# Weights of every second one-hot group on ScalarE, stores of the first unit a tile ahead, and the second up tile three chunks behind the first

## The edit

In the experts the rows of the even groups are no longer multiplied by VectorE. ScalarE does it with four scaled copies of 128 elements in place, one for each token (`weigh`), with the weight of a token from a third plane of `chosen` in SBUF, which `choose` now fills too. Odd groups stay on VectorE. `hot_done` becomes two semaphores. ScalarE weighs the first group of a unit at the head of its tile, behind `finish` of the tile before, and every other even group n + 2 behind the copy of group n; so the first group of a tile is weighed in the tile before, ahead of `high_part`. The stores of the first unit are put one tile earlier in SyncE's loop. One semaphore (`dot_gelu`) is merged into another.

In the feed-forward tile 1 runs three chunks behind tile 0, `weight_low(1)` moves one chunk later, all seven additions of squares go behind `weight_low(2)`, and the convolution of the last up tile moves from step 45 to step 46.

```diff
+FIRST_STORE_AFTER = (4, 4, 5, 6, 7, 8, 9, 10)
...
-        chosen = sb("chosen", [P, 2, DENSE])
+        chosen = sb("chosen", [P, 3, DENSE])
...
-                            if t == last + STORE_AFTER[part]:
+                            if t == last + (STORE_AFTER if half else FIRST_STORE_AFTER)[part]:
                                 store_part(half, part)
...
-                    pe.wait_ge(hot_done, n + 1)
+                    if n % 2 == 0:
+                        pe.wait_ge(hot_done_act, PER * (n // 2 + 1))
+                    else:
+                        pe.wait_ge(hot_done_dve, n // 2 + 1)
...
+                def weigh(n):
+
+                    if n % 2:
+                        return
+                    act.wait_ge(hot_equal, n + 1)
+                    for i in range(PER):
+                        token = n * PER + i
+                        nc.scalar.activation(rws[:, n % 2, i, :], rws[:, n % 2, i, :], ACT.Copy, scale=chosen[:, 2, token:token + 1]
+                                             ).then_inc(hot_done_act, 1)
...
-                    nc.scalar.activation(chosen[:, :, dense_of(b)], B[:, 4, 0:2 * P].rearrange("p (a n) -> p a n", a=2), ACT.Copy
+                    nc.scalar.activation(chosen[:, :, dense_of(b)], B[:, 4, 0:3 * P].rearrange("p (a n) -> p a n", a=3), ACT.Copy
...
+                    if groups and groups[0] % GROUPS == 0:
+                        weigh(groups[0])
                     for n in groups[:-1]:
                         copy_out(n)
+                        if (n + 2) % GROUPS > 1:
+                            weigh(n + 2)
                     if t + 2 < TILES:
                         high_part(t + 2)
                     if block_begun(t + 1):
                         choose(block_begun(t + 1))
                     for n in groups[-1:]:
                         copy_out(n)
+                        if (n + 2) % GROUPS > 1:
+                            weigh(n + 2)
                     finish(t)
...
-                                            chosen[:, :, four].unsqueeze(3).to_broadcast(pairs), ALU.is_equal).then_inc(hot_equal, 1)
+                                            chosen[:, 0:2, four].unsqueeze(3).to_broadcast(pairs), ALU.is_equal).then_inc(hot_equal, 1)
+                    if n % 2 == 0:
+                        return
...
-    TOGETHER_AT = 2
+    BEHIND = 3
...
-    TAPS_AT = [min(t + LAG, UP + (t - UP + 4) // 2) for t in range(UP)]
+    TAPS_AT = [min(t + LAG, UP + (t - UP + 4) // 2) for t in range(UP - 1)] + [UP + 2]
...
-                    if c == TOGETHER_AT:
+                    if c == BEHIND:
                         pe.wait_ge(low_done, 2)
-                        for earlier in range(TOGETHER_AT):
-                            up_chunk(1, earlier)
-                    if c >= TOGETHER_AT:
-                        up_chunk(1, c)
+                    if c >= BEHIND:
+                        up_chunk(1, c - BEHIND)
+                for c in range(KD - BEHIND, KD):
+                    up_chunk(1, c)
...
-                    if c == TOGETHER_AT - 1:
+                    if c == BEHIND - 1:
                         weight_low(1)
-                for c in range(1, 4):
-                    add_square(c)
                 weight_low(2)
-                for c in range(4, KD):
+                for c in range(1, KD):
                     add_square(c)
                 weight_low(3)
```

More of the change, by code:

```diff
@@ L1831, in experts_phase @@
     KEYS_PART = KEYS // STORES
-    (scored, scores_out, steps, passed, exp_need, exp_done, turned, chosen_out, hot_equal, hot_done, spread_done, copied,
+    (scored, scores_out, steps, passed, exp_need, exp_done, turned, chosen_out, hot_equal, hot_done_act, hot_done_dve, spread_done, copied,
      u_high, u_low, u_low_tail, u_done, gelu, v_high, v_low, v_done, a_full, a_high, a_low, added,
-     row_index, tables, dotted, dot_gelu, row_weight, v_used, sparse_turned) = k.sems(
-        name, "scored scores_out steps passed exp_need exp_done turned chosen_out hot_equal hot_done spread_done copied "
+     row_index, tables, dotted, row_weight, v_used, sparse_turned) = k.sems(
+        name, "scored scores_out steps passed exp_need exp_done turned chosen_out hot_equal hot_done_act hot_done_dve spread_done copied "
               "u_high u_low u_low_tail u_done gelu v_high v_low v_done a_full a_high a_low added "
-              "row_index tables dotted dot_gelu row_weight v_used sparse_turned")
+              "row_index tables dotted row_weight v_used sparse_turned")
     rows_in = k.sems(name, " ".join(f"rows_in{r}" for r in range(ROW_SLOTS)))
@@ L2089, in _ @@
                 act.wait_ge(dotted, P)
-                nc.scalar.activation(dots[:], dots[:], ACT.Gelu_apprx_tanh).then_inc(dot_gelu, 1)
+                nc.scalar.activation(dots[:], dots[:], ACT.Gelu_apprx_tanh).then_inc(row_weight, 1)
                 for r in range(RING):
@@ L2263, in one_hots @@
                                             token_weights[:, here:here + PER].unsqueeze(2).to_broadcast([P, PER, P]), ALU.mult
-                                            ).then_inc(hot_done, 1)
+                                            ).then_inc(hot_done_dve, 1)
                 route_scores(0)
@@ L2296, in _ @@
                 assert dots_done[0] == P
-                dve.wait_ge(dot_gelu, 1)
+                dve.wait_ge(row_weight, 1)
                 nc.vector.tensor_tensor(dots[:], dots[:], row_w[:], ALU.mult).then_inc(row_weight, 1)
@@ L2321, in add_row @@
                     if first:
-                        dve.wait_ge(row_weight, 1)
+                        dve.wait_ge(row_weight, 2)
                         nc.vector.tensor_scalar(sparse, gathered[r], dots[:, 0:1], None, ALU.mult).then_inc(v_used, 1)
```

## The computation

```python
u = jnp.take(u_tab, idx, axis=0)
act = jax.nn.gelu(jnp.einsum('nhkd,nd->nhk', u, hb))
out = jnp.einsum('nhk,nhkd->nd', w * act, jnp.take(v_tab, idx, axis=0))
```

```python
h = rms_norm(x, ffn_pre_norm[l])
u = causal_depthwise_conv(jnp.einsum('bsd,df->bsf', h, w_up[l]), conv_w[l], conv_b[l])
u_gate, u_val = jnp.split(u, 2, axis=-1)
y = jax.nn.gelu(u_gate, approximate=True) * u_val
y = jnp.einsum('bsf,fd->bsd', y, w_down[l])
```

## Where the time went without the edit

| | |
|---|---|
| median of three runs | 2839.97 us |
| the profiled execution's own time | 2840.36 us |
| its span, first to last instruction | 2838.6 us |
| mean granted TensorE clock | 0.991 of full |
| TensorE matmul busy | 2764.1 us (97%) |
| VectorE busy | 1928.0 us (68%) |
| ScalarE busy | 1031.3 us (36%) |
| GpSimd busy | 610.1 us (21%) |

### Profiler output for the unedited kernel

The page is one execution under the profiler, slowest core; times in us unless marked ns, Lnnn a source line. Parts: engine busy times, 40 slices in busy tenths (PEclk is TensorE's granted clock), DMA queues, the critical chain, the costliest instruction groups (busy, mean ns, idle before and its releaser), DMA issues. The chain is left out here.

```text
span 2838.6 us, 42880 instructions
## 1 busy us (share of the span) xinstructions
PE 2764.1 (97%) x15970; PEld 2465.0 (87%) x15970; DVE 1928.0 (68%) x3332; ACT 1031.3 (36%) x1502; POOL 610.1 (21%) x432
## 2 busy tenths in 40 slices
PE   8999999999999999999999999999999999899998
PEld 7886778898787898999999999999998777788877
DVE  7766553444445589899968678888887664588843
ACT  6443342224333343344443333333334433322222
POOL 4332000000000166555663222222221000100000
PEclk9999999999999999999999999999999999999999
DMA  3111222201323267888899989999996212233332
GB/s 129 53 53 48 76 93 80 84 30 67 97 90 104 91 203 256 256 281 282 285 293 362 332 314 336 333 334 334 335 335 222 67 45 67 67 97 92 94 87 77
DMA packets 254582, 488.29 MB, mean 172 GB/s; under 512 B 102737, under 2 KB 160209, under 8 KB 253666
## 3 DMA queue, kind: packets, MB, share of 16 engines
q1 hardware_dynamic: 199138, 326.88, 35.9%
q0 software_dynamic: 36864, 134.23, 12.9%
q10 hardware_dynamic: 18432, 25.17, 2.4%
HBM read 437.97 MB, written 48.23 MB: 171 GB/s over the span
## 5 line engine op out<-in xcount | busy, mean ns | idle before, releaser
L285 PE MATMUL banks<-experts_third,weights_low 128*128 128x384 f32 x1024 | 348.2, 340 | 0.0
L283 PE MATMUL banks<-experts_third,weights_high 128*128 128x384 f32 x1024 | 345.2, 337 | 1.1 <-DVE experts_third L2316 1.1
L284 PE MATMUL banks<-experts_third,weights_high 128*128 128x384 f32 x1024 | 345.1, 337 | 0.0
L2086 ACT ACTIVATE weights_high<-weights_raw 128x1024 fp32r<-128x1024 f32 x128 | 135.8, 1061 | 345.3 <-PE banks L285 345.3
L283 PE MATMUL banks<-hn_high,weights_high 128*128 128x264 f32 (+1 forms) x736 | 254.8, 346 | 4.0 <-DVEq L2676 1.7
L2127 POOL TENSOR_TENSOR weights_low<-weights_raw,weights_high 128x1024 fp32r<-128x1024 f32 x63 | 151.4, 2404 | 491.1 <-ACT weights_high L2029 490.8
L285 PE MATMUL banks<-hn_high,weights_low 128*128 128x264 f32 (+1 forms) x736 | 246.5, 335 | 0.0
L284 PE MATMUL banks<-hn_low,weights_high 128*128 128x264 f32 (+1 forms) x736 | 246.4, 335 | 0.0
L283 PE MATMUL banks<-hb_high,weights_high 128*128 128x384 f32 x688 | 239.6, 348 | 2.3 <-POOL weights_low L2127 2.2
L285 PE MATMUL banks<-hb_high,weights_low 128*128 128x384 f32 x688 | 233.2, 339 | 0.0
L284 PE MATMUL banks<-hb_low,weights_high 128*128 128x384 f32 x688 | 233.2, 339 | 0.0
(11 more groups left out here) (575 smaller groups left out, 7094.1 us busy)
## 6 DMA issues: line engine op xcount, KB each, us to landing
weights_raw<-in_u SPq DMA_DIRECT2D x128, 512.0 KB, 6.2
weights_raw<-in_v SPq DMA_DIRECT2D x128, 512.0 KB, 5.8
early_experts<-experts_A ACTq DMA_DIRECT2D x128, 192.0 KB, 4.7
shared<-early_experts SPq DMA_DIRECT2D x128, 192.0 KB, 6.1
weights_raw<-in_w_up SPq DMA_DIRECT2D x44, 512.0 KB, 3.4
expert_weights<-shared SPq DMA_DIRECT2D x40, 512.0 KB, 7.0
shared<-expert_weights SPq DMA_DIRECT2D x128, 160.0 KB, 5.3
weights_raw<-in_w_xbc SPq DMA_DIRECT2D x24, 512.0 KB, 3.4
```

Of the source, the lines that this page charges most:

```text
L283: nc.tensor.matmul(to, w[0], x[0], start=start, stop=False)
L284: nc.tensor.matmul(to, w[0], x[1], start=False, stop=False)
L285: return nc.tensor.matmul(to, w[1], x[0], start=False, stop=stop)
L2086: nc.scalar.activation(high[:, r % 2, :], raw[:, r, :], ACT.Copy).then_inc(v_high, 1)
```

## Expected

TensorE, 97% busy, was paced by VectorE in spread tiles, 8.54 us each. Experts +12.4, feed-forward head -2.6 and tail -2.5 made +7.3 on 2840.36: 2847.7, or 2847.3 by the median, given as 2847; range 2836 to 2853.

## Measured

Change in run time: +0.28%.

The changed kernel takes 2849.22 us (median of 20 runs, 2841.11 to 2856.17), the kernel before 2841.3 beside it: ratio 1.0028, 95% interval 1.0021 to 1.0036, so 6 to 10 us slower. The profiled execution took 2847.27 us with a span of 2845.4; before it was 2840.36 and 2838.6. The two traces differ by 6.8 us, the medians by 7.9. Three runs of two experiments (2988, 3026 and 6313 us) lie far outside that spread and stand in no comparison.

What follows compares the result with a forecast made beforehand.

Steps and rivals of the forecast that it cites:

- Tiles with a dot: Spread tiles in the experts: 8.72 us from tile to tile against 8.54 before; 18 tiles, +3.2 us.
- C and D: Third and fourth groups of a spread tile; expected sign: VectorE idle before their comparisons, with TensorE named as releaser.
- the multiplication was the load: Rival, first groups of the 18 dot tiles: VectorE's relief reaches TensorE, -14.6 instead of +3.2, 2828.7 us; chance 0.12.
- the slot that B frees: Spread tile: the fourth group's comparison can't begin before the second group's matmuls are done; a link of 1.26 us.
- Heads of units four and six: First groups there: weighing behind the gelu makes the weight load 1.6 later, plus 0.4 lost lead; together +4.0 us.
- Units one, three, five and the router: Unit heads: longer product costs 0.6 each, +1.8; VectorE ending units earlier shortens two of three router waits, -0.6 us.
- Unit two and the stores: Start of unit two: first group waits behind tile 43's later load; about +4 us, bounds -5 and +6.
- The same times: Eight stores behind unit one: the queue sets their times, last issue 1175.67, landed 1185.77, loads between one place later.
- the 5 us of the rival: Unit two: stores come a tile, 4.2 us, earlier, giving -5 instead of +4, 2838.3 us; chance 0.16.
- Feed-forward, head: Start of the feed-forward: the 2.21 us wait at 2463.01 goes; -2.6 us taken, between -1.5 and -3.7.
- about as long at chunk 3: Feed-forward head: TensorE gets chunk 2 two microseconds earlier, then waits about as long at chunk 3, 2.6 us.
- Feed-forward, tail: Around 2712 us: the 2.55 us wait and 1.5 of slow clock go, waits of 0.6 and 0.9 remain; -2.5 us.

Runs made afterwards that it cites:

- part two: Only the change's order of stores and loads behind unit one, on the kernel before: ratio 1.0001 (0.9992 to 1.001).

## Afterwards

### Why the prediction was right

The sum, +7.3 us, lies inside the measured 6 to 10; 2847.0 was given and 2849.22 measured, within the range. The chain in the tile and the wait at the heads are the mechanism that the traces show. The sizes behind them missed in both directions, so that the sum agrees this closely is luck. Step by step:

- **Tiles with a dot.** 8.72 us predicted, 8.73 measured, with VectorE idle ahead of C and D and TensorE as releaser. 18 tiles gave 18 x 0.165 = 3.0 us, where 3.2 stood. VectorE's idle time was 1.44 us a tile, where about 1.2 stood. Four copies: 1.27 predicted, 1.28 measured. The Trainium skill ("ScalarE: Activation LUTs", Rules for kernel authors) would give 1.63 for four, if its budget for one activation is taken four times. The trace doesn't agree: one copy lasts 0.39 us, and the next begins about 0.3 after it began, so that four in a row overlap. The rival "the multiplication was the load" failed at the link I named, the slot that B frees; moving the dot alone shows that the chain, not the load, was the limit.
- **Heads of units four and six.** +1.6 and 0.4 of lead each. The distance to the kernel before grew by 1.54 and 1.56 at the heads and by 0.52 and 0.53 in the tile behind, of which 0.165 each is counted with the 18 tiles. Together 3.8 for 4.0.
- **Units one, three, five and the router.** 1.8 less 0.6 was predicted. Both sizes were too small: the heads' waits grew by 0.6, 1.4 and 0.9, and the router's fell from 3.7 to 1.5. The distance to the kernel before changed by +0.95, -0.82 and +0.88 at these three heads: 1.0 for 1.2. Much of the growth is the same lateness of VectorE, booked at another wait.
- **Unit two and the stores.** The first group was put at 1185.4 and came at 1185.45, behind tile 43's load. The third was put at 1189.2, plus something for the slow clock, and came at 1191.42. The distance to the kernel before grew by 2.9 us from the last group of unit one to that of unit two; without the 0.5 of its three tiles that is 2.4, where +4 stood. "The same times" came true for the last store, but for two reasons that cancel: the first issue was 1.5 us later than before, and from it to the last landing the eight took 39.3 us instead of 41.1. The due tile does move the stores a little in the traces, by the 1.5 us between the means above, and by 3 us in the trace of part two, where unit two gained the 5 us of the rival. In the change unit two lost time all the same, and no measured time shows a gain.
- **Feed-forward, head.** -2.6 predicted, -1.9 measured. The 2.21 at tile two went, as said. But the chunk waits did not shrink by the 1.5 that the sum took: they grew, from 4.5 us (and 0.4 more put down to "issue") to 5.4, which leaves -1.3 to -1.7. Nor did the slow clock cost the 1.1 more: in the 8 us from just before the end of the long wait the granted clock was 0.62 before (2448.3 to 2456.3) and 0.66 in the change (2461.2 to 2469.2). The two misses nearly cancel. One of them is "about as long at chunk 3" with 2.6 us: the third wait was 3.38. `weight_low(1)` and the low part behind it keep the lengths that they had a chunk earlier, so the whole wait of 3.38, which the earlier trace rows have as 3.4, moved with them:

```profile
2458.06 1.72 DVE L3773 TENSOR_TENSOR weights_low<-weights_raw,weights_high 128x1024 fp32r<-128x1024 f32 x1
2459.70 1.75 DVE L3778 SCALAR_TENSOR_TENSOR ffn_low<-x,norm,ffn_high 128x512 fp32r<-128x512 f32 x1
```

- **Feed-forward, tail.** -2.5 predicted and measured, waits of 0.59 and 1.08 for 0.6 and 0.9. But 1.5 of it is the slow stretch, which one trace doesn't have behind the same wait; the order of work is worth 1.0.

3.0 + 3.8 + 1.0 + 2.4 is 10.2. Another 0.4 comes in steps of 0.05 to 0.1 within the fourth tile of the other five units, and together that is the shift at the last group (10.67) within rounding, where the forecast had 12.4. About 1 us more came in between there and the feed-forward (11.7 at 2446.87 against 2435.15), which the forecast doesn't have; where it arises stays open. Less 1.9 and 2.5 it is the 7.3 us at the last sums (2836.54 against 2829.22), the predicted +7.3 out of parts that are not the predicted ones.

### What to carry over

Before work is taken off the engine that a wait names, follow the chain of who frees what from one tile to the next: an engine that is relieved of a piece may only wait earlier, and the price of a longer path decides. Hand over the piece that has something else to run beside it (here the group followed by the dot), not the one that everything waits for. To tell a full engine from a chain, move one piece of work within the order without changing its amount: a full engine doesn't notice.

### What the runs showed that was not expected

- The slow clock isn't bound to a wait of a given length: a wait of 2.55 us at 2712 had it behind it in the kernel before (0.86 granted in the window), one of 2.54 in another kernel had not (1.00). In the one comparison there is, it cost 1.55 us. In the window 1180 to 1200 us it was granted 0.83 in the kernel before and the change, 0.91 in the weighing alone, and 1.00 in the store order alone, where the longest wait was 1.22.
- Four activations in place of 128 elements each, one behind the other on the same engine with a scale from SBUF, take 1.26 to 1.29 us, 0.32 each, in all traces that have them.
- With the stores' order unchanged, first issue to last landing of eight stores varied from 39.3 to 41.3 us between kernels that issue the same transfers, and from 37.6 to 39.2 between two traces of one and the same kernel with the change's order.
